# Adaptive-norm transformer block with 32 experts: the last of eight loop passes written out behind the count check

**Profiler page.** The page is one execution under the profiler, slowest core; times in us unless marked ns, Lnnn a source line. Parts: engine busy times, 40 slices in busy tenths (PEclk is TensorE's granted clock), DMA queues, the critical chain, the costliest instruction groups (busy, mean ns, idle before and its releaser), DMA issues.

```text
span 1172.0 us, 20236 instructions
## 1 busy us (share of the span) xinstructions
PE 1062.0 (91%) x8230; PEld 706.6 (60%) x8230; DVE 343.3 (29%) x844; ACT 133.5 (11%) x280; POOL 72.9 (6%) x34
## 2 busy tenths in 40 slices
PE   4997797999999999999999999999999999999994
PEld 4766454765656565656565656565656565656562
DVE  6357748421212121212121313121212121212132
ACT  1102242100010001000100010001000100010002
POOL 0029504000000000000000000000000000000000
PEclk8898588899999999999999999999999999999997
DMA  9997136799999999999999999999999999999991
GB/s 378 405 405 331 72 126 260 307 407 422 371 422 421 420 422 422 422 421 422 421 422 422 422 422 423 422 421 423 422 421 423 421 423 422 421 422 422 422 420 51
DMA packets 66280, 449.54 MB, mean 384 GB/s; under 512 B 8534, under 2 KB 10888, under 8 KB 12456
## 3 DMA queue, kind: packets, MB, share of 16 engines
q1 hardware_dynamic: 65744, 447.57, 92.6%
q10 hardware_dynamic: 360, 1.00, 0.3%
q0 software_dynamic: 144, 0.52, 0.1%
HBM read 447.99 MB, written 1.07 MB: 383 GB/s over the span
## 4 chain that ended last, share of the span: by engine, by line
PE 86%; DVE 8%; issue 2%; ACT 2%; DMA 1%; POOLq 0%; POOL 0%; SPq 0%; DVEq 0%
PE bank L1103 38%; PE bank L1169 19%; PE bank L1070 6%; PE bank L1078 5%; PE bank L1100 5%; PE bank L865 4%; PE bank L1157 2%; DVE prob L647 2%; DVE prob L567 2%; ACT late L526 2%; PE bank L985 1%; DVE late L777 1%; DVE late L779 1%; PE bank L916 1%; PE bank L929 1%
## 5 line engine op out<-in xcount | busy, mean ns | idle before, releaser
L1103 PE MATMUL bank<-ring,late 128*64 128x256 f32 x4096 | 473.6, 380 | 0.0
L1103 PEld LDWEIGHTS bank<-ring,late 128*64 128x64 f32 x4096 | 291.2, 137 | 147.9 <-issue 2.9
L1169 PE MATMUL bank<-ring,late 128*64 128x256 f32 x2048 | 228.1, 381 | 22.0 <-ACT late L526 22.0
L1169 PEld LDWEIGHTS bank<-ring,late 128*64 128x64 f32 x2048 | 144.2, 137 | 98.9 <-ACT late L526 29.6
L790 DVE COPY late<-bank 64x512 f32<-64x512 f32 x32 | 21.9, 683 | 242.5 <-PE bank L1169 242.5
L777 DVE TENSOR_SCALAR late<-bank 128x256 f32<-128x256 f32 x64 | 27.2, 425 | 221.6 <-PE bank L1103 221.6
L770 DVE TENSOR_SCALAR late<-bank 128x512 f32<-128x512 f32 x32 | 22.1, 692 | 216.6 <-PE bank L1103 216.6
L1100 PE MATMUL bank<-hT,late 128*64 128x256 f32 x512 | 77.0, 379 | 0.0
L1078 PE MATMUL bank<-late 128*128 128x512 f32 x128 | 63.0, 637 | 5.9 <-issue 5.9
L1070 PEld LDWEIGHTS bank<-late,xn_rows 128*128 128x128 f32 x544 | 64.2, 197 | 6.8 <-issue 6.2
L1070 PE MATMUL bank<-late,xn_rows 128*128 128x128 f32 x544 | 67.4, 284 | 0.5 <-DVE late L734 0.5
(11 more groups left out here) (154 smaller groups left out, 640.4 us busy)
## 6 DMA issues: line engine op xcount, KB each, us to landing
ring<-w_experts SPq DMA_DIRECT2D x384, 1024.0 KB, 19.7
ring<-w_head SPq DMA_DIRECT2D x36, 1024.0 KB, 16.0
late<-bias_lines SPq DMA_DIRECT2D x1, 2048.0 KB, 22.1
x_rows<-x SPq DMA_DIRECT2D x2, 512.0 KB, 3.7
gates<-b_ada_row SPq DMA_DIRECT2D x2, 512.0 KB, 18.6
ring<-w_kv SPq DMA_DIRECT2D x2, 512.0 KB, 15.7
out<-xn_rows SPq DMA_DIRECT2D x2, 512.0 KB, 2.6
xn_rows<-b_out POOLq DMA_DIRECT2D x1, 512.0 KB, 8.5
```

Of the source, the lines that this page charges most:

```text
L1103: last = pe.matmul(to[half * SLOTS:(half + 1) * SLOTS, c * QW:(c + 1) * QW], xT_e[:, e // 2 % 2, k, odd * SLOTS:(odd + 1) * SLOTS], ring[: ...
L1169: last = pe.matmul(Y[rows * SLOTS:(rows + 1) * SLOTS, c * QW:(c + 1) * QW], actT[:, blk * P + part * SLOTS:blk * P + (part + 1) * SLOTS], ...
```

**Old kernel.**

| what | value |
|---|---|
| time, median of 3 | 1176.02 us (1175.94 to 1176.25) |
| profiled execution: its own time | 1173.78 us |
| profiled execution: span | 1172.0 us |
| TensorE matmuls busy | 1062.0 us (91%) |
| VectorE, ScalarE, GpSimd busy | 343.3, 133.5, 72.9 us |
| mean rate of the DMAs | 384 GB/s |
| chain that ended last | 86% TensorE, 8% VectorE, 2% issue |

**Reference program.**

```python
logits = (t @ w_router + b_router).astype(jnp.float32)
top_val, top_idx = lax.top_k(logits, TOP_K)          # TOP_K = 4
top_w = jax.nn.softmax(top_val, axis=-1)
combine = jnp.sum(jax.nn.one_hot(top_idx, N_EXPERTS, dtype=jnp.float32) * top_w[..., None], axis=1)
for e in range(N_EXPERTS):                           # 32
    gu = t @ w_gate_up[e] + b_gate_up[e]
    g = jnp.minimum(gu[:, :D_FF], SWIGLU_LIMIT)
    u = jnp.clip(gu[:, D_FF:], -SWIGLU_LIMIT, SWIGLU_LIMIT)
    y = ((u + 1) * (g * jax.nn.sigmoid(SWIGLU_ALPHA * g))) @ w_down[e] + b_down[e]
    out = out + combine[:, e:e + 1] * y
```

**Patch.** All four engines now loop over one pass less. The check of the count and the branch over the further rounds stand behind the seventh pass, and the eighth pass is written out as straight code that runs on into the end of the kernel. Further rounds are turned by one pass to fit: each does the eighth pass of one round and then the first seven of the next. The count is stored less one, by one more small VectorE instruction ahead of the experts.

```diff
-            with nc.Fori(begin, ITERS, engines=[eng.engine], hint_back_edge=True) as p:
+            last = ITERS - 1
+            with nc.Fori(begin, last, engines=[eng.engine], hint_back_edge=True) as p:
                 body(p, p)
             eng.wait_ge(routed, 1)
-            busiest = eng.value_load(peak[0:1, 0:1], min_val=1, max_val=S)
-            with eng.If(busiest > SLOTS):
-                with eng.Fori(1, (busiest + (SLOTS - 1)) // SLOTS) as r:
-                    with eng.Fori(0, ITERS) as p:
-                        body(r * ITERS + p, p)
-            return (busiest + (SLOTS - 1)) // SLOTS * ITERS
+            spill = eng.value_load(peak[0:1, 0:1], min_val=0, max_val=S - 1)
+            with eng.If(spill >= SLOTS):
+                with eng.Fori(0, spill // SLOTS) as r:
+                    body(r * ITERS + last, last)
+                    with eng.Fori(0, last) as p:
+                        body(r * ITERS + (ITERS + p), p)
+            body(spill // SLOTS * ITERS + last, last)
+            return spill // SLOTS * ITERS + ITERS
...
-            v.tensor_reduce(peak[0:1, 0:1], bank[3][0:1, 0:NE], AX.X, ALU.max)
+            link(v.tensor_reduce(top_stat[0:1, 0, 3:4], bank[3][0:1, 0:NE], AX.X, ALU.max))
+            v.tensor_scalar(peak[0:1, 0:1], top_stat[0:1, 0, 3:4], 1.0, None, ALU.subtract)
```

**Predicted.** TensorE was taken to bound the expert passes. Terms -5.0 - 2.2 + 5.9 + 0.8 + 2.5 gave +2.0 us, shaved to +1.8, so 1177.8 us was expected, range 1173.0 to 1182.0.

**After the run.** New time over old: 1.0086, so slower.

| kernel | time, median | ratio to before, 95% interval |
|---|---|---|
| before | 1175.98 us (1175.1 to 1176.25) | |
| changed | 1185.59 us (1183.99 to 1188.5) | 1.0086 (1.0065 to 1.0107) |

Both medians are of four executions. The change made the kernel 9.6 us slower, outside the range given. The profiled execution of the changed kernel took 1186.34 us, with a span of 1184.6 us.

The account below looks back on a forecast made before the run.

Parts of the forecast that it names:

- the size of the pause in its new place: Between passes seven and eight: TensorE's pause moves there at the same 5.9 us or a little more, with 0.8 us added.
- the 0.8 us for the traffic: Between passes seven and eight: added to the pause for loading code beside 422 GB/s of weights instead of 11 GB/s.
- The clock in the eighth pass: After the moved pause: the clock drops, some 5 us at half speed, costing about 2.5 us of matmul work.
- the clock terms are the same effect twice: Clock at the end and between passes: reason given for shaving the sum from +2.0 to +1.8 us.
- The gain at the end: Around the last scatter: 5.0 us of pause gone, and about 2.2 us saved by the clock.
- That a pause between passes isn't absorbed: Expert passes: TensorE is busy 109.30 of 116 us and never waits for weights, so a pause moves the end.
- The extra VectorE instruction: The added VectorE instruction: worth at most 0.2 us, and probably hidden.
- The way to the other side: Pass boundary: exit, check and branch partly overlap, pause only about 2 us, clock stays up, about 1171 us; faster had chance 0.2.

**Why the prediction was wrong.**

The prediction was 1177.8 us, at most 1182.0; measured were 1185.59 us, against 1175.98 us before.

**The main cause.** On leaving its loop and on branching over the rounds that don't run, TensorE stands still until its code is loaded, and that takes about twice as long beside the weight loads. At the quiet end of the kernel the two stalls took 3.4 and 3.33 us, and beside 416 GB/s of weight loads, between passes seven and eight, 6.1 and 6.02 us. So the change moved the pause to where it is about twice as long: 11.34 us there, and 1.92 us more after 15 matmuls, against 5.88 us at the end. What grew was the wait before the load of the code begins: in the branch, the packet of 16 KB of code started 1.0 us into the stall in quiet and 3.6 us into it under load, and took 0.96 and 1.11 us itself. With the weight loads of the eighth pass cut to an eighth, and TensorE's code untouched, the pause was 6.83 us, the 1.92 us were gone and the kernel took 1177.83 us. With loads added behind the loop of the kernel before, and again no change to TensorE's code, the pause at its end grew from 5.88 to 11.57 us. Where in the path of the DMAs the code's packet is held up is not shown.

The Trainium skill, in "Runtime: NRT & Kernel Launch", section "Instruction fetch mechanics", says that code is loaded ahead only in sequence, by a DMA queue that the sequencer drives itself, and that a taken branch out of the loaded part waits for a DMA. The traces agree: no packet of TensorE's instruction queue runs in the loop of the kernel before from 425 to 1151 us, one runs in each stall behind the exit and at the branch, and the stall ends 1.3 to 1.5 us after it has landed.

**The step that failed: the size of the pause in its new place.** The prediction took 5.9 us plus 0.8 us for the traffic, so 6.7 us. The measured pauses sum to 13.26 us (11.34 + 1.92). With 4.0 us for the clock in the middle instead of 2.5, and 6.9 us gained at the end instead of 7.2, the trace adds up to +10.3 us where the forecast had +2.0. The mechanism was named rightly, code loaded beside the weights, but the 0.8 us for the traffic was a guess with no row behind it, and where it had 0.8 us the runs showed 5.5 us on the pause itself and 1.92 us of a second pause that it didn't have. One thing in the trace of before could have warned: TensorE's branch alone took 3326 ns there, so the pause was two stalls in a row, and the traffic, 422 GB/s at the new place against 11 GB/s, stretches each of them. That the changed kernel with its loads cut took 1177.83 us, what was forecast, shows the same from the other side: the forecast fits a move into a nearly quiet place (41 GB/s).

**The clock in the eighth pass: right for one pause, too small for two.** It was put at 2.5 us. Pass eight was 5.88 us longer, 1.92 us of that the second pause, so about 4.0 us are slower matmuls. Behind a single pause pass eight lost 1.9 us (3.98 us of pause, only the exit moved), 2.0 us (5.43 us, the branch left out) and 2.5 us (6.83 us, the loads cut), as forecast. In the changed kernel the granted clock fell twice: it was 0.50 up to 1052.3 us, 1.00 around the second pause, and 0.50 again from 1056 to 1059.2 us. Behind the second pause 32 weight matmuls took 5.42 us instead of 3.62 us; these 1.8 us cover the 1.5 us by which 2.5 us fell short. The sum was also shaved by 0.2 us because "the clock terms are the same effect twice"; they are one effect in two places, a gain at the end and a cost in the middle, and both count in full.

**The gain at the end: right.** Forecast were 5.0 us of pause and 2.2 us of clock, 7.2 us together; from the last weight matmul to the end the trace shows 13.36 us instead of 20.24 us, 6.9 us less. The last scatter waited 0.97 us, for VectorE's copy, and took 3.70 us instead of 6.17 us. The forecast had VectorE's copy done 0.85 us after the last weight matmul; its rows give 0.73 us (1151.76 to 1152.49), and the wait was 0.97 us, so this slip cost nothing. The clock gave 2.5 us, not 2.2, but the part behind the scatter took 8.7 us instead of 8.2.

**That a pause between passes isn't absorbed: right.** From 300 to 1150 us of the kernel before TensorE waited for VectorE and ScalarE alone, never for weights:

```profile
PE bank L1157 <- DVE late L779: 29.6, 30, 1.0
PE bank L1169 <- ACT late L526: 20.6, 30, 0.7
```

So DMAs running on during its pause gave nothing back: the pass behind the pause was not shorter than before but 5.88 us longer.

**The extra VectorE instruction: nothing to be seen.** From VectorE's first slot numbers (L726 before, L729 after) to the first expert matmul it is 7.49 us before and 7.62 us after (211.26 to 218.75, 213.38 to 221.00), so it cost at most 0.13 us, of the 0.2 us allowed for it.

**The way to the other side**, a pause of 2 us with straight code loaded ahead, did not come. Even with the exit alone between the passes, and the check left at the end, TensorE paused for 3.98 us; that kernel took 1176.38 us, ratio 1.001 (1.0 to 1.0019) to before. With exit and check in the middle but no branch it was 5.43 us and 1176.16 us. Neither is faster than before: what the end gains (5.1 and 6.9 us), the middle takes back.

The second pause of 1.92 us looks like one more stall for code: a packet of 16 KB on TensorE's instruction queue started at 1052.04 us, landed at 1053.13, and TensorE went on at 1054.58. Open stays why it appears only in the changed kernel, and neither where only the exit was moved nor where the branch was left out, though both leave the loop beside full traffic. That TensorE has less loaded code ahead of it behind a far branch than behind a loop's exit fits, but wasn't tested.

**What to carry to other kernels.**

The price of TensorE's jump over unused code depended on the DMA traffic beside it, not only on the jump: here 3.3 us in quiet, 6.0 us beside 416 GB/s. Before moving such a jump off the end of a kernel, ask whether the engine that makes it has slack in the new place, and what DMAs run there; here, in the middle of a stretch bound by that engine, nothing made up for the pause, and TensorE's clock fell with it. For this branch the quiet end was the cheaper place; the exit alone could move with no gain and a loss of 0 to 0.2% at most (1176.38 us against 1175.60 us). Before putting a price on such a pause, look at what it is made of: two stalls that each double are not worth 0.8 us.

**What the runs showed of the hardware that was not expected.**

- The stall of TensorE for code grew with the traffic by about as much in both places: for the branch from 3.33 to 6.11 us at the end, and from 3.54 us (beside 41 GB/s) to 6.02 us between the passes, both beside 416 GB/s. The packet of 16 KB of code is not what grew (0.96 us in quiet, 1.1 us under load); it started 3.6 us into the stall instead of 1.0 us. The packets of TensorE's code take only about 1% of the DMA engines' time in the pause.
- The price differs by engine, and the branch's own row doesn't tell all of it. At the end of the kernel before ScalarE's branch took 62 ns and TensorE's 3326 ns, each over its own code for the further rounds (a pass has 938 matmuls on TensorE and 15 instructions on ScalarE). VectorE in the middle of the changed kernel had an 82 ns branch, and then 5.43 us of issue. Whether the length of the code that is jumped over makes the difference wasn't tested.
- After a pause of 5.43 us TensorE ran its first 16 weight matmuls in 3.68 us instead of 1.90 us; so this pause had a second price in the work behind it, 2.0 us on top of the 5.43 us. A pause of 1.92 us, soon behind a long one, was followed by a lower clock again (0.50 from 1056 to 1059.2 us), and cost about 1.8 us of matmul time besides itself.
